# Column halves and diagonal blocks in the chain of scan states, and ScalarE function tables loaded by hand

### Which function is being tuned?

```python
def wkv7_scan(r, w, k, v, kk, a, s0, reverse):
    def step(S, inp):
        r_t, w_t, k_t, v_t, kk_t, a_t = inp
        sa = jnp.einsum('bhij,bhj->bhi', S, -kk_t)
        S = (S * w_t[:, :, None, :] + sa[..., None] * (kk_t * a_t)[:, :, None, :]
             + v_t[..., None] * k_t[:, :, None, :])
        y = jnp.einsum('bhij,bhj->bhi', S, r_t)
        return S, y
    ...
def rwkv7_direction(r, k, v, kk, decay, a_rate, k_a, r_k, s0, reverse):
    ...
def parallel_mixer(h, s_f0, s_b0, ...):
    ...
    w_log = -jax.nn.softplus(-(w_decay0 + jnp.einsum('btdr,drc->btdc', jnp.tanh(w_dn), w_decay_up))) - 0.5
    decay = jnp.exp(-jnp.exp(w_log))
    a_rate = jax.nn.sigmoid(a0 + jnp.einsum('btdr,drc->btdc', a_dn, a_up))
    ...
    kk = kk * lax.rsqrt(jnp.sum(jnp.square(kk), axis=-1, keepdims=True) + 1e-12)
```

### What was edited?

Three products of the chain are cut up, in `part`. X and U take their stationary operand in two halves of 64 columns, each writing 64 of the 128 output rows. The state update computes only the two diagonal 64x64 blocks. Besides, ScalarE's function tables are loaded by explicit instructions in all phases, and with them every automatic load is gone; Ln and Exp of the scan share one table set.

```diff
+            act.preload_act_table_set("sigmoid_and_others")
             act.wait_ge(s_cond, 32)
...
                 done = lambda j: act.wait_ge(s_job, NJ * i + JOBS.index(j) + 1)
+                if n == J_DEC0:
+                    act.preload_act_table_set("sigmoid_and_others")
+                if n == J_NORM:
+                    act.preload_act_table_set("natural_log_exp_and_others")
...
                             cs = slice(h * HD, (h + 1) * HD)
-                            last = pe.matmul(X[:, cs], NRR[:, p0 + h, 0, :], Vt[m][:, c, cs], start=(c == CT or h == 0), stop=(c == CT),
-                                             skip_group_check=True)
+                            for ts in HALVES:
+                                last = pe.matmul(X[ts, cs], NRR[:, p0 + h, 0, ts], Vt[m][:, c, cs], start=(c == CT or h == 0), stop=(c == CT),
+                                                 skip_group_check=True)
...
                             cs = slice(h * HD, (h + 1) * HD)
-                            last = pe.matmul(Ups[:, cs], TT[:, c, 2 * dr + h, :], Xs[dr][:, cs], start=True, stop=True)
+                            for ts in HALVES:
+                                last = pe.matmul(Ups[ts, cs], TT[:, c, 2 * dr + h, ts], Xs[dr][:, cs], start=True, stop=True)
...
-                        pe.matmul(Sps, Bt[m][dr][:, c, :], U(dr, c), start=True, stop=False)
-                        pe.matmul(Sps, Kt[m][dr][:, c, :], Vt[m][:, c, :], start=False, stop=True).then_inc(s_sn, 1)
+                        for hs in HALVES:
+                            pe.matmul(Sps[hs, hs], Bt[m][dr][:, c, hs], U(dr, c)[:, hs], start=True, stop=False)
+                        for hs in HALVES:
+                            last = pe.matmul(Sps[hs, hs], Kt[m][dr][:, c, hs], Vt[m][:, c, hs], start=False, stop=True)
+                        last.then_inc(s_sn, 1)
...
+            act.preload_act_table_set("sqrt_and_others")
             high_w(0, 0)
...
             turned(CT - 1)
+            act.preload_act_table_set("exp_and_others")
             exps(0)
+            act.preload_act_table_set("sqrt_and_others")
             root(CT)
             turned(CT)
+            act.preload_act_table_set("exp_and_others")
             exps(1)
...
+            act.preload_act_table_set("sigmoid_and_others")
             rounds(act, body)
...
+            act.preload_act_table_set("sqrt_and_others")
             for t in range(NT):
                 act.wait_ge(s_st, t + 1)
```

### What does the profiler show before the change?

The page is one execution under the profiler, slowest core; times in us unless marked ns, Lnnn a source line. Parts: engine busy times, 40 slices in busy tenths (PEclk is TensorE's granted clock), DMA queues, the critical chain, the costliest instruction groups (busy, mean ns, idle before and its releaser), DMA issues. The chain is left out here.

```text
span 2587.1 us, 53026 instructions
## 1 busy us (share of the span) xinstructions
PE 2341.0 (90%) x23671; PEld 1432.7 (55%) x23671; DVE 931.1 (36%) x1618; ACT 671.6 (26%) x1335; POOL 337.6 (13%) x386
## 2 busy tenths in 40 slices
PE   6999997687988887988799489999999999999997
PEld 4999996466766766767694323333333333333333
DVE  3344310656457466454436411212121212121214
ACT  2122221446446456454310101111111111111111
POOL 0000000225224224224004300000000000000000
PEclk7999998699899899889999699999999999999998
DMA  9363332010000000000372399999999999999984
GB/s 352 117 239 108 109 109 76 20 43 14 19 19 16 22 11 20 27 7 10 123 247 73 119 409 389 402 383 403 382 405 384 404 385 403 383 404 384 403 328 163
DMA packets 181001, 537.94 MB, mean 208 GB/s; under 512 B 13382, under 2 KB 54054, under 8 KB 180648
## 3 DMA queue, kind: packets, MB, share of 16 engines
q1 hardware_dynamic: 176872, 523.17, 53.1%
q0 software_dynamic: 2976, 10.16, 1.8%
q10 hardware_dynamic: 928, 1.23, 0.1%
HBM read 504.15 MB, written 30.38 MB: 207 GB/s over the span
## 5 line engine op out<-in xcount | busy, mean ns | idle before, releaser
L1831 PE MATMUL ps_h_lat<-w_piece,xT 128*64 128x512 f32 x2048 | 456.0, 598 | 10.1 <-DVE hidden L1957 7.5
L1831 PEld LDWEIGHTS ps_h_lat<-w_piece,xT 128*64 128x64 f32 x2048 | 145.5, 138 | 314.0 <-issue 314.0
L1856 PE MATMUL ps_y_lat<-w_piece,hiddenT 128*64 128x512 f32 x1024 | 232.6, 596 | 0.0
L1840 PE MATMUL ps_h_ctx<-w_piece,xT 128*16 128x512 f32 x2048 | 226.1, 593 | 0.0
L1951 DVE TENSOR_TENSOR hidden<-sigmoid_lat,ps_h_lat 64x1024 f32<-64x1024 f32 x32 | 39.1, 1223 | 506.8 <-ACT sigmoid_ctx L1724 506.8
L325 PE MATMUL ps_in<-hT_hi,w_in_hi 128*128 128x320 f32 x752 | 173.8, 312 | 3.0 <-issue 3.0
L325 PE MATMUL ps_in<-hT_lo,w_in_hi 128*128 128x320 f32 x752 | 172.3, 310 | 0.0
L325 PE MATMUL ps_in<-hT_hi,w_in_lo 128*128 128x320 f32 x752 | 171.8, 310 | 0.0
L666 POOL TENSOR_TENSOR Mo<-x,levels_sb 128x256 f32<-128x256 f32 x200 | 154.9, 801 | 100.8 <-PE ps_scan L938 100.8
L1722 ACT ACTIVATE sigmoid_lat<-ps_h_lat 64x1024 f32<-64x1024 f32 x32 | 32.6, 1018 | 469.2 <-PE ps_h_lat L1831 469.2
L1856 PEld LDWEIGHTS ps_y_lat<-w_piece,hiddenT 128*64 128x64 f32 x1024 | 70.0, 137 | 137.8 <-issue 137.1
(11 more groups left out here) (309 smaller groups left out, 3639.9 us busy)
## 6 DMA issues: line engine op xcount, KB each, us to landing
w_piece<-in_w_e SPq DMA_DIRECT2D x192, 2048.0 KB, 17.8
w_ada<-in_w_ada SPq DMA_DIRECT2D x12, 2048.0 KB, 15.6
w_in_raw<-in_w_in SPq DMA_DIRECT2D x23, 1024.0 KB, 6.4
rkv_scratch<-projected SPq DMA_DIRECT2D x24, 320.0 KB, 6.5
rkv_T<-rkv_scratch SPq DMA_DIRECT2D x7, 960.0 KB, 4.8
gates_scratch<-projected SPq DMA_DIRECT2D x16, 320.0 KB, 6.8
gate_sb<-gates_scratch SPq DMA_DIRECT2D x8, 640.0 KB, 6.8
x<-in_x_sample SPq DMA_DIRECT2D x8, 512.0 KB, 12.3
```

The costliest lines, as they stand in the source:

```text
L1831: last = pe.matmul(psA[rows, cs], x[:, k, A], w[:, q, cs], start=(k == 0), stop=(k == KD - 1))
L1840: last = pe.matmul(psB[GRP[g], :], x[:, k, B], w[:, q, c * 512:(c + 1) * 512], start=(k == 0), stop=(k == KD - 1))
L1856: last = pe.matmul(psY[rows, :], hT[:, f, A], w[:, q, c * 512:(c + 1) * 512], start=(hf == 0 and f == 0), stop=(hf == 1 and f == FK - 1))
```

### What were the times without the change?

| | |
|---|---|
| time, median of 3 | 2582.98 us (2582.22 to 2594.88) |
| profiled execution | 2588.96 us, its span 2587.1 us |
| mean granted TensorE clock | 0.951 |
| TensorE matmul busy | 2341.0 us (90%) |
| VectorE busy | 931.1 us (36%) |
| ScalarE busy | 671.6 us (26%) |
| scan, 547 to 1250 us: TensorE / VectorE / ScalarE busy | 600.17 / 384.15 / 349.82 us |
| ScalarE table loads, 1283 ns each | L708 x8, L710 x8, L747 x8, L749 x8, L700 x7, L1377 x2, L1381 x2, and one each at L392, L1722, L2029 |
| one tile's chain: first X products (context chunk and first latent chunk) | from 842.34 us |
| X products of the chain's next steps, n = 1, 2, 3 | from 856.90, 861.77, 868.40 us |
| last U product of that chain | from 872.54 us |
| first pair products of the next tile | from 878.63 us |

### What was predicted before the run?

It took TensorE in the scan's chain of states as the bound: 2583 us less 40 (chain), 7 (loads before the exponential) and 1 (other phases' loads) gave 2535 us, between 2512 and 2564.

### What happened to the run time?

Run time went down by 0.79%.

The changed kernel takes 2566.09 us (median of 7, 2559.52 to 2571.43) against 2582.22 us for the kernel before (median of 7 beside it). The ratio is 0.9921, 95% interval 0.9902 to 0.994: 0.8% faster, about 20 us by the ratio (the two medians differ by 16 us), where 48 us were forecast.

The account below looks back on a forecast made before the run.

Parts of the forecast that it names:

- 5 us a tile: Scan's chain of states: about 5 us of TensorE's saving exposed in each tile, 40 us in all.
- 77 us off TensorE: Scan, eight tiles: cutting X, U and the state update saves TensorE 25 + 20 + 32 = 77 us.
- the engine that others wait for: Chain of states: TensorE holds up the other engines, busy 22.50 of 24 us at granted clock 0.65.
- the estimated 0.045 us: Chain's cut products: a 128x64 piece with 64 moving columns takes 0.045 us, a pair 0.09.
- The table loads: ScalarE: loading before the exponential saves about 1 us in each of seven tiles; other phases 1 or 2 us.
- those loads were hidden: Next tile's pair products: two loads of 1.28 us hide behind TensorE, whose period is the same without them.
- The clock as the rival: Whole chain: half-array instructions keep the lower clock, costing about 8 us a tile, 2605 us; slower had chance 0.04.

### Why was the prediction right in its sign and wrong in its size?

**Main cause of the measured outcome.** The 20 us come in about equal parts from the two halves of the change: with the hand-written table loads alone the kernel is 11 us faster than before (ratio 0.9957, interval 4 to 18 us), with the cut products alone 12 us (0.9955, 6 to 17 us). That the products give 12 us and not the 40 forecast has its reason in the chain of states: at full clock a tile's chain sheds 2.72 us of TensorE's busy time (28.40 to 25.68 us) and about 1.3 us of its length (32.25 to 30.95 us in the third tile, 31.88 to 30.59 us in ordinary ones), where 5 us were forecast. The rest of the busy time comes back as waits for VectorE.

**The step that failed: 5 us a tile.** The forecast took 77 us off TensorE in eight tiles, called 5 us of it exposed in each tile, 40 us in all, and named TensorE as the engine that others wait for, from a stretch where it was busy 22.50 of 24 us. That stretch ran at a granted clock of 0.65. There eight U instructions on TensorE took 1.81 us, against 1.00 us at full clock, while ScalarE's copies behind them took 0.28 us at either. The 24 us that begin as far ahead of a chain, but at full clock, in the kernel before (length, TensorE busy and instructions, granted clock, DMA share, GB/s):

```profile
937.99:961.99 24.00, 19.93 (x188) 1.00 0.08 24
```

So TensorE idles 4.1 us where it idled 1.5 us, and less of what is taken off it counts. Measured at full clock the exposed saving is 1.3 us a tile, 10 us in eight. It lies in three places of an ordinary chain: 0.57 us in the first double step (9.67 to 9.10 us from first X to next step's X), 0.20 us in the next step (5.35 to 5.15 us) and 0.48 us in the one after it (6.64 to 6.16 us).

**Where the saving went: VectorE.** One direction's state has to be scaled and added on VectorE before the next X may start, and the second direction's follows on the same engine. The changed kernel, around the end of a first double step at full clock (timeline, all engines):

```profile
738.86 0.89 DVE L1182 SCALAR_TENSOR_TENSOR bonus<-bonus,par_cur,rkv_T 128x640 f32<-128x640 f32 x1
...
739.84 1.26 DVE L1231 TENSOR_SCALAR Sctx<-ps_scan,exp_total 64x64 f32<-64x64 f32 x4
...
741.20 0.58 DVE L1233 SCALAR_TENSOR_TENSOR S<-ps_scan,exp_total,S 64x64 f32<-64x64 f32 x2
741.86 0.28 DVE L1218 TENSOR_SCALAR x<-S,exp_total 128x128 f32<-128x128 f32 x1
...
742.20 0.45 PE L991 MATMUL ps_scan<-Vt,NRR 128*64 128x64 f32 x8 [1.47 <-DVE x L1218]
```

TensorE had started the last state product at 739.25 us, but VectorE was still at the next tile's bonus, then at the context state, and X started at 742.20 us. Over the run X waited 18.2 us for VectorE in place of 4.7 us. In one ordinary chain at full clock of the kernel before (942.33 to 974.21 us), of one with X and U cut and the state update whole (831.51 to 862.59 us), and of the changed kernel (542.49 to 573.08 us), the wait is (us in total, times, longest):

```profile
PE ps_scan L985 <- DVE x L1208: 0.9, 3, 0.3
PE ps_scan L986 <- DVE x L1210: 1.3, 3, 0.6
PE ps_scan L991 <- DVE x L1218: 2.4, 4, 1.5
```

This wait grows by 1.5 us from the first to the last, and TensorE's idle time in the chain by 1.4 us: so what came back is, as far as the trace tells, the wait for VectorE. The middle kernel shows the state update's part: in the third tile, cutting it too takes 1.5 us of busy time and only 0.55 us of length, and the wait grows by 1.0 us. No run moved VectorE's work out of the way, so what a chain would gain without it is not shown.

**Unlike neighbours: a smaller loss, its size open.** The forecast summed the pieces and asked nothing of the places between them. In the kernel before the product with the state took 0.28 us to the next start; unchanged, but behind half-width pieces, it took 0.33 us. With three more products in halves, the filling matmuls among them, the kernel came to 2531.26 us, 35 us below the changed one, and the eight X pieces took 0.28 us and not 0.38 us to the next start. Part of those 35 us is shorter filling matmuls and pieces that overlap, and 11 us lie in inversions that this edit did not touch, so the total is not the price of the shape changes.

**The saving on TensorE itself.** Forecast 77 us over eight tiles; at full clock it is 2.72 us a tile, 22 us in eight. This is the larger part of the miss. The forecast divided a group's busy time by its count: 0.169 us for an X product, 0.152 us for U, 0.218 us for the state update. These groups mix both clock levels, and the busy time of a product covers some of the next one's. The kernel before, one step of a chain at full clock (TensorE's timeline):

```profile
953.22 0.66 PE L985 MATMUL ps_scan<-Vt,NRR 128*128 128x64 f32 x4 [0.28 <-DVE x L1208]
953.71 0.44 PE L988 MATMUL ps_scan<-x,AR 128*128 128x128 f32 x2
953.99 0.49 PE L962 MATMUL ps_scan<-causal_sb 128*128 128x384 bf16 x2
954.31 1.00 PE L994 MATMUL ps_scan<-Xs,x 128*128 128x64 f32 x8
955.15 0.72 PE L859 MATMUL ps_scan<-ident_sb,K 128*128 128x128 f32 x5
955.70 0.39 PE L998 MATMUL ps_scan<-x,Bt 128*128 128x128 f32 x2
955.93 0.39 PE L999 MATMUL ps_scan<-Vt,Kt 128*128 128x128 f32 x2
```

From start to start four X instructions take 0.49 us, eight of U 0.84 us, two of the state update 0.23 us: 0.12, 0.105 and 0.11 us each. The pieces took 0.048 us (eight of X in 0.38 us) and 0.038 us (sixteen of U in 0.61 us) in the changed kernel, near the estimated 0.045 us. So the pieces were sized about right, and the whole products were not. That 1.3 of 2.72 us is exposed, about half, as 40 of 77 us was, is luck: both numbers of the forecast were too large, by factors of 3.5 and 3.8. The Trainium skill ("TensorE: Matmul & The Clock Gate", section "LDWEIGHTS (loading the stationary operand)") says that a load takes longer with more columns, not with more rows. The trace agrees in direction: the median weight load of X took 192 ns for 128 columns and 138 ns for 64.

**The table loads.** Forecast: about 1 us in each of seven tiles, from the load before the exponential alone, and 1 us elsewhere. The trace bears out the 1 us a tile. ScalarE in the changed kernel (timeline):

```profile
797.38 1.28 ACT L697 ACT_TABLE_LOAD   x1
798.67 0.80 ACT L713 ACTIVATE e_T<-ps_scan,eps_sb 128x640 f32<-128x640 f32 x1
799.55 0.74 ACT L715 ACTIVATE e_T<-e_T 128x640 f32<-128x640 f32 x1
800.32 0.70 ACT L718 ACTIVATE Vt<-ps_scan 128x640 f32<-128x640 f32 x1
```

The exponential follows its logarithm at once, where 1.28 us of load stood between them. In tiles with the same start of the inversion, its last round begins 35.6 us into it (816.30 us), in place of 36.7 us (831.22 us). The pair products, with two loads before and none after, took 16.68 us in both kernels: those loads were hidden, as forecast. The Trainium skill ("ScalarE: Activation LUTs", section "What ACT_TABLE_LOAD costs") gives 1283 ns for the load, and the trace has 1283 ns. It adds a drain of some 1380 ns to each switch. Here the next activation began 0.01 us after the load (813.34 + 1.28, then 814.63 us in the kernel before), so the measurement decides: 1.28 us.

The kernel with the hand-written loads alone gained 11 us, and its six inversions in the profile 11 us (286.2 to 275.0 us). Not all of that is the loads. All six have a short spell at the lower clock some 8 to 12 us in (a granted clock of 0.60 from 791.14 to 795.14 us), and their last round begins at 34.8 to 35.1 us, 0.7 us earlier than in the changed kernel, which has the same loads and no such spell (1.00 from 788.73 to 792.73 us). That is some 4 of the 11 us. Why a slower spell goes with an earlier last round is not shown. With the products cut as well the six inversions took 282.5 us, 7 us more than with the loads alone; the missing spells are some 4 of these 7 us, and the rest was not told apart. With the products alone cut they took 290.3 us, 4 us more than before. So part of what the products save in the chains is lost again behind them.

**The clock as the rival.** The way to the other side was that half-array pieces keep the clock at its lower level through the whole chain, for 8 us more a tile and 2605 us. (Eight us in each of eight tiles, added to 2535 us, is 2599 us.) It did not happen: seven chains held 22 us of the lower level after and 52 us before. The clock went the other way and helped. In this pair of profiles some 9.5 of the 18.5 us that seven chains lost are its part, an estimate from their lengths at full clock. The clock also goes with the scatter between runs, 15 us before and 12 us after: of the changed kernel the fastest run, 2559.52 us, had a mean granted clock of 0.960 and the slowest, 2571.43 us, 0.953. With X and U cut, the state update whole and automatic table loads the kernel took 2564.52 us, 11 us less than with the update cut as well, and had 3 us at the lower clock in its seven chains in place of 33 us. So the clock can outweigh what a cut saves at full clock; what decides when it falls is open, and with it the clock's share in the medians.

### What carries over to other kernels?

Read what a product is worth on the path from a stretch at full clock, and from start to start: at the lower clock TensorE's share looks larger than it is, and a group's busy time divided by its count holds time that the next product shares. When an engine in a chain of handovers is made faster, look at once at the next one in it, here VectorE with two directions in a row. Compare like with like: the third tile's chain was 0.4 us longer than the others at full clock, before and after, a third of the effect sought. A product cut into pieces of another shape than its neighbours' may pay for the change, so look at the starts on either side, and time an edit with its fillers' length held fixed.

### What did the runs show of the hardware that was not expected?

- Neighbours of another width go with 0.05 to 0.1 us more to the next start: eight X pieces took 0.38 us before a whole-width product and 0.28 us before a half-width one; the whole product with the state took 0.33 us behind half-width pieces and 0.28 us behind whole ones.
- Half-width bf16 pieces on alternate halves overlap: four of 192 moving columns took 0.16 us to the next start, where two whole ones of 384 took 0.42 us.
- A kernel with less work for TensorE can be slower: cutting the state update took 1.5 us of busy time and 0.55 us of length out of a full-clock chain (31.49 to 30.94 us in the third tile), and yet the kernel went from 2564.52 to 2575.72 us. The profiles show more time at the lower clock beside it (33 against 3 us in seven chains); the cause is open.
- An instruction that loads a function table on ScalarE took 1283 ns and nothing beside: the activation behind it began 0.01 us after its end.
